# Output projection in 512-column products over two half contractions, with the residual rows loaded during the gates

## The diff under test

The output projection has two jobs for each half of the columns, 512 columns by four of the eight contraction blocks; a token tile's 512 columns stay open in a PSUM bank (banks 0, 1, 2, 4, 5) until the second half contraction. The residual rows and the router weights are loaded at the first `o_mem` job, into an `h_tok` at another offset; the first chunk of the down weights takes its old place. The gain of the norm is multiplied into the router weights once, instead of into each transposed block. Blocks 4 to 7 of the router work are taken per token tile (four transposes and four 128-column products of one tile), each behind its tile's add. VectorE and ScalarE work on 512 columns of a tile at a time.

```diff
--- before.py
+++ after.py
@@ -103,8 +103,8 @@
 
     jobs, steps = [], []
 
-    def job(src, c0, n, kb):
-        jobs.append((src, c0, n, kb))
+    def job(src, c0, n, kb, k0=0):
+        jobs.append((src, c0, n, kb, k0))
         return len(jobs) - 1
 
     def tile(kind, args, j=None):
@@ -223,25 +223,17 @@
                 for i in range(2):
                     tile("gate", (n, 4 * half + 2 * c + i, i), j)
                 steps.append(("end", j))
-    for c in range(4):
-        j = job("out", 256 * c, 256, KB)
-        for t in range(TB):
-            tile("out", (t, c), j)
-        steps.append(("end", j))
-
-        for kb in range(2 * c - 4, 2 * c - 2):
-            if kb >= 0:
-                steps.append(("route", kb))
-        for kb in range(2 * c - 2, 2 * c):
-            if kb >= 0:
-                steps.append(("turn_h", kb))
-    for kb in (4, 5):
-        steps.append(("route", kb))
-    for kb in (6, 7):
-        steps.append(("turn_h", kb))
-    for kb in (6, 7):
-        steps.append(("route", kb))
-
+    beside = {(1, 0, 0): [("turn_h", 0)], (1, 0, 1): [("turn_h", 1), ("route", 0)],
+              (1, 0, 2): [("turn_h", 2), ("route", 1)], (1, 0, 3): [("turn_h", 3), ("route", 2)],
+              (1, 1, 0): [("route", 3)], (1, 1, 1): [("turn_h", 4)], (1, 1, 2): [("route", 4), ("turn_h", 5)],
+              (1, 1, 3): [("route", 5), ("turn_h", 6), ("route", 6), ("turn_h", 7), ("route", 7)]}
+    for half in range(2):
+        for kh in range(2):
+            j = job("out", 512 * half, 512, 4, 4 * kh)
+            for t in range(TB):
+                steps.append(("out", half, kh, t, j))
+                steps += beside.get((half, kh, t), [])
+            steps.append(("end", j))
 
     ordered, queued = [], []
     for n, st in enumerate(steps):
@@ -434,10 +426,10 @@
         gate_s = [at(f"gate_s{i}", [P, S], (200 + 2 * i) * K) for i in range(2)]
         m_hi = at("m_hi", [P, KB, S], 80 * K, F32R)
         m_lo = at("m_lo", [P, KB, S], 176 * K, F32R)
-        h_tok = at("h_tok", [P, TB, D], 0)
+        h_tok = at("h_tok", [P, TB, D], 160 * K)
         hn_t = [at(f"hn_t{i}", [P, S], (192 + 2 * i) * K) for i in range(2)]
-        route_w = at("route_w", [P, KB, N_EXP], 200 * K)
-        junk_h = at("junk_h", [P, 256], 201 * K)
+        route_w = at("route_w", [P, KB, N_EXP], 204 * K)
+        junk_h = at("junk_h", [P, HALF], 200 * K)
         hr_tok = at("hr_tok", [P, TB, D], 80 * K)
 
         logit_t = at("logit_t", [N_EXP, S], 196 * K)
@@ -454,7 +446,7 @@
 
         gu_w = [[at(f"gu_w{i}{c}", [P, 4, FF], off * K) for c, off in enumerate(offs)]
                 for i, offs in enumerate(((16, 112, 128, 144), (96, 48, 64, 80)))]
-        down_w = [at(f"down_w{c}", [P, 4, D], off * K) for c, off in enumerate((160, 32))]
+        down_w = [at(f"down_w{c}", [P, 4, D], off * K) for c, off in enumerate((0, 32))]
         xs_cur = at("xs_cur", [P, D], 178 * K)
         xs_t = at("xs_t", [P, KB, P], 182 * K)
         hidden_t = at("hidden_t", [P, 4, P], 186 * K)
@@ -463,8 +455,8 @@
         ye_hi = at("ye_hi", [P, HALF], 192 * K, F32R)
         ye_lo = at("ye_lo", [P, HALF], 194 * K, F32R)
         one_hot = at("one_hot", [P, S], 196 * K, F32R)
-        tok_row = at("tok_row", [P, S], 204 * K)
-        tok_int = at("tok_int", [P, S], 202 * K, mybir.dt.int32)
+        tok_row = at("tok_row", [P, S], 202 * K)
+        tok_int = at("tok_int", [P, S], 198 * K, mybir.dt.int32)
         fin_g = at("fin_g", [P, D], 178 * K)
         junk_b = at("junk_b", [P, D], 186 * K)
 
@@ -476,7 +468,7 @@
         soft_m = at("soft_m", [P, 4, 2], SM + 1408)
         soft_s = at("soft_s", [P, 4, 2], SM + 1440)
         soft_r = at("soft_r", [P, 4, 2], SM + 1472)
-        h_part = at("h_part", [P, TB, 4], SM + 1152 + 96)
+        h_part = at("h_part", [P, TB, 2], SM + 1152 + 96)
         eps_col = at("eps_col", [P, 1], SM + 1504)
         route_b = at("route_b", [P, N_EXP], SM + 1536)
         gain_rows = at("gain_rows", [GAIN_ROWS, P], 200 * K)
@@ -508,6 +500,7 @@
         pt_done = [sem("pt_done_act"), sem("pt_done_dve")]
         silu_ready, gate_used, merged_hi, merged_lo = sem("silu_ready"), sem("gate_used"), sem("merged_hi"), sem("merged_lo")
         dve_seq = sem("dve_seq")
+        out_mm, out_added, route_scaled = sem("out_mm"), sem("out_added"), sem("route_scaled")
         hsq_done, hsum_ready, hroot_done, hr_ready, hr_stored = (sem(x) for x in ("hsq_done", "hsum_ready", "hroot_done", "hr_ready", "hr_stored"))
         hnt_ps, hnt_ready, routed, tok_ready = sem("hnt_ps"), sem("hnt_ready"), sem("routed"), sem("tok_ready")
         logit_ready, logit_tok, soft_in, soft_exp, aff_ready, aff_ps, top_ready, top_ps, slots_ready = (
@@ -591,17 +584,31 @@
                 return (bank[0], bank[1]) if t == 2 else (bank[5], bank[4])
             return (bank[2], bank[3]) if t % 2 == 0 else (bank[6], bank[7])
 
+        out_job = next(j for j in range(n_jobs) if jobs[j][0] == "out")
+        out_banks = (0, 1, 2, 4, 5, 0, 1, 2)
+
+        def out_step(half, kh, t):
+
+            return 8 * half + 4 * kh + t + 1
+
+        def wait_job(eng, j):
+
+            if j >= out_job:
+                eng.wait_ge(out_mm, 4 * (j - out_job + 1))
+            else:
+                eng.wait_ge(acc_done, job_end[j])
+
         block = ctx.enter_context(nc.Block())
 
 
         @block.sync
         def _(sp):
             def load_job(j):
-                src, c0, n, kb = jobs[j]
+                src, c0, n, kb, k0 = jobs[j]
                 if j >= 2:
                     sp.wait_ge(w_lo_ready, QUARTERS * (j - 1))
                 sp.dma_start(w_view(w_raw[j % 2], j),
-                             w_src[src][:, c0:c0 + n].rearrange("(k p) n -> p k n", p=P)).then_inc(raw_in[j % 2], 16)
+                             w_src[src][P * k0:P * (k0 + kb), c0:c0 + n].rearrange("(k p) n -> p k n", p=P)).then_inc(raw_in[j % 2], 16)
 
             for m in range(MB):
                 sp.dma_start(mem_tok[:, m, :], ins["mem"][0, P * m:P * m + P, :]).then_inc(mem_in[m], 16)
@@ -637,12 +644,11 @@
                 src = ins["w_down"][0, e, c * 512:(c + 1) * 512, :]
                 sp.dma_start(down_w[c][:], src.rearrange("(k p) n -> p k n", p=P)).then_inc(down_in[c], 16)
 
-            out_job = next(j for j in range(n_jobs) if jobs[j][0] == "out")
+            resid_job = next(j for j in range(n_jobs) if jobs[j][0] == "o_mem")
             for j in range(4, n_jobs):
-                if j == out_job + 2:
-
-                    sp.wait_ge(acc_done, last_gate + 1)
-                    sp.wait_ge(gate_used, 3 * KB)
+                if j == resid_job:
+
+                    sp.wait_ge(acc_done, n_phase[1])
                     for t in range(TB):
                         sp.dma_start(h_tok[:, t, :], x_dram[COLS_PER_TILE * t:COLS_PER_TILE * (t + 1)]).then_inc(resid_in, 16)
                     sp.dma_start(route_w[:], ins["w_router"][0].rearrange("(k p) e -> p k e", p=P)).then_inc(route_in, 16)
@@ -656,7 +662,7 @@
             load_gate_up(1, 1, 0)
             sp.wait_ge(w_lo_ready, QUARTERS * n_jobs)
             load_down(0, 1)
-            sp.wait_ge(acc_done, job_end[n_jobs - 2])
+            wait_job(sp, n_jobs - 2)
             load_gate_up(1, 1, 1 + n_jobs % 2)
 
             for t in range(TB):
@@ -767,7 +773,7 @@
                 if q == 0:
                     act.wait_ge(raw_in[j % 2], 16 * (j // 2 + 1))
                     if j >= 2:
-                        act.wait_ge(acc_done, job_end[j - 2])
+                        wait_job(act, j - 2)
                 part = quarters(j, q, end)
                 act.activation(w_hi[j % 2][:, part], w_raw[j % 2][:, part], ACT.Copy).then_inc(w_hi_ready, end - q)
 
@@ -820,7 +826,18 @@
                     act.wait_ge(hnt_ps, kb + 1)
                     if kb >= 2:
                         act.wait_ge(routed, kb - 1)
-                    act.activation(hn_t[kb % 2][:], TR[kb % 2][:], ACT.Copy, scale=gain_t[:, G_FFN + kb:G_FFN + kb + 1]).then_inc(hnt_ready, 1)
+                    act.activation(hn_t[kb % 2][:], TR[kb % 2][:], ACT.Copy).then_inc(hnt_ready, 1)
+                    continue
+                if st[0] == "out":
+
+                    _, half, kh, t, _ = st
+                    if kh == 1:
+                        act.wait_ge(out_added, 4 * half + t + 1)
+                        if n_out > 0:
+                            act.wait_ge(hsq_done, n_out)
+                        n_out += 1
+                        act.activation(junk_h[:], h_tok[:, t, HALF * half:HALF * half + HALF], ACT.Square,
+                                       accum_out=h_part[:, t, half:half + 1]).then_inc(hsq_done, 1)
                     continue
                 if st[0] == "unit":
                     u = unit_at(st, COPY_LAG)
@@ -857,16 +874,6 @@
                 kind, args = st[1], st[2]
                 a = acc_of[n]
                 ps = ACC[bank_of[a]]
-                if kind == "out":
-
-                    t, c = args
```

(88 more changed lines are left out.)

## What the kernel has to compute

```python
merged = (gates[:, :, 0] * (y_na @ w_o_na[l])
          + gates[:, :, 1] * (y_mla @ w_o_mla[l])
          + gates[:, :, 2] * (y_mem @ w_o_mem[l]))
h = h + merged @ w_out[l]                       # 512 x 1024 by 1024 x 1024
h = h + expert_choice_ffn(rmsnorm(h, g_ffn[l]), w_router[l], b_router[l],
                          w_gate[l], w_up[l], w_down[l])
...
def expert_choice_ffn(x, w_router, b_router, w_gate, w_up, w_down):
    cap = EC_FACTOR * s // N_EXPERTS            # 64
    logits = jnp.einsum('bsd,de->bse', x, w_router) + b_router
    aff = jax.nn.softmax(logits, axis=-1)
    g, idx = lax.top_k(aff.transpose(0, 2, 1), cap)
    xs = jax.vmap(lambda xb, ib: xb[ib])(x, idx)
    ...
```

## The kernel as it stood

| | before |
|---|---|
| time, median of 3 runs | 1145.43 us (1143.93 to 1147.77) |
| span of the profiled execution | 1148.4 us |
| TensorE (PE) busy | 986.1 us, 86% |
| VectorE (DVE) busy | 450.0 us, 39% |
| ScalarE (ACT) busy | 316.8 us, 28% |
| DMA moved | 258.99 MB, mean 226 GB/s |
| mean granted TensorE clock | 0.947 |

### Profiler output for the unedited kernel

The page is one execution under the profiler, slowest core; times in us unless marked ns, Lnnn a source line. Parts: engine busy times, 40 slices in busy tenths (PEclk is TensorE's granted clock), DMA queues, the critical chain, the costliest instruction groups (busy, mean ns, idle before and its releaser), DMA issues.

```text
span 1148.4 us, 12804 instructions
## 1 busy us (share of the span) xinstructions
PE 986.1 (86%) x5077; PEld 599.1 (52%) x5077; DVE 450.0 (39%) x773; ACT 316.8 (28%) x579; POOL 42.0 (4%) x39
## 2 busy tenths in 40 slices
PE   4669999996899999999979269999896969889794
PEld 4558966763555888888879123333332323323231
DVE  3322377657676223344431713232322232323134
ACT  5232466554466323323322200110100101000002
POOL 0080000001000000000000000000000000000000
PEclk9889999999999999999989789999898989989898
DMA  9842120011110132332299659999999999999994
GB/s 236 91 139 92 56 92 15 26 40 55 58 53 1 38 110 76 108 110 74 74 300 408 247 215 409 409 409 409 410 409 409 410 409 410 409 410 409 410 409 166
DMA packets 102534, 258.99 MB, mean 226 GB/s; under 512 B 13821, under 2 KB 46490, under 8 KB 102490
## 3 DMA queue, kind: packets, MB, share of 16 engines
q1 hardware_dynamic: 101098, 253.92, 60.6%
q0 software_dynamic: 1152, 4.19, 1.0%
q10 hardware_dynamic: 240, 0.26, 0.1%
HBM read 254.04 MB, written 4.39 MB: 225 GB/s over the span
## 4 chain that ended last, share of the span: by engine, by line
PE 63%; DMA 13%; SPq 10%; DVE 9%; issue 3%; ACT 2%; DVEq 0%; ACTq 0%; POOLq 0%
PE bank L1213 13%; DMA down_w<-in_w_down 11%; PE bank L975 11%; PE bank L976 10%; PE bank L977 10%; PE bank L1237 8%; SPq L634 5%; SPq L628 2%; PE bank L1039 2%; PE bank L997 2%; PE bank L1194 2%; PE bank L1005 2%; DMA h_tok<-in_x 1%; SPq L621 1%; ACT w_hi L772 1%
## 5 line engine op out<-in xcount | busy, mean ns | idle before, releaser
L1213 PE MATMUL bank<-gu_w,xs_t 128*64 128x512 f32 x1024 | 229.8, 597 | 0.0
L1237 PE MATMUL bank<-down_w,hidden_t 128*64 128x512 f32 x512 | 124.7, 643 | 46.3 <-DMA down_w<-in_w_down 39.6
L1266 DVE TENSOR_TENSOR w_lo<-w_raw,w_hi 128x2048 fp32r<-128x2048 f32 (+4 forms) x68 | 94.2, 1389 | 159.4 <-ACT w_hi L772 159.3
L1213 PEld LDWEIGHTS bank<-gu_w,xs_t 128*64 128x64 f32 x1024 | 71.2, 137 | 140.1 <-issue 139.7
L975 PE MATMUL bank<-nt_hi,w_hi 128*128 128x512 f32 (+1 forms) x336 | 136.4, 406 | 3.6 <-DVE nt_lo L1393 1.9
L977 PE MATMUL bank<-nt_hi,w_lo 128*128 128x512 f32 (+1 forms) x336 | 131.4, 391 | 0.0
L976 PE MATMUL bank<-nt_lo,w_hi 128*128 128x512 f32 (+1 forms) x336 | 131.4, 391 | 0.0
L1237 PEld LDWEIGHTS bank<-down_w,hidden_t 128*64 128x64 f32 x512 | 38.1, 148 | 122.5 <-issue 76.0
L1483 DVE TENSOR_TENSOR h_tok<-bank,h_tok 128x512 f32<-128x512 f32 x128 | 79.2, 681 | 25.8 <-PE bank L1194 25.8
L772 ACT ACTIVATE w_hi<-w_raw 128x2048 fp32r<-128x2048 f32 (+4 forms) x68 | 79.5, 1175 | 24.5 <-DMA w_raw<-in_w_mem_kv 15.0
L1500 DVE SCALAR_TENSOR_TENSOR ye_lo<-bank,slot_gain,ye_hi 128x512 fp32r<-128x512 f32 x16 | 12.0, 751 | 182.3 <-ACT ye_hi L955 182.3
(11 more groups left out here) (229 smaller groups left out, 1403.4 us busy)
## 6 DMA issues: line engine op xcount, KB each, us to landing
gu_w<-in_w_gate SPq DMA_DIRECT2D x32, 2048.0 KB, 23.1
gu_w<-in_w_up SPq DMA_DIRECT2D x32, 2048.0 KB, 23.9
down_w<-in_w_down SPq DMA_DIRECT2D x31, 2048.0 KB, 16.7
w_raw<-in_w_in SPq DMA_DIRECT2D x22, 1024.0 KB, 5.2
w_raw<-in_w_mem_kv SPq DMA_DIRECT2D x4, 1024.0 KB, 8.9
w_raw<-in_w_out SPq DMA_DIRECT2D x4, 1024.0 KB, 9.5
x_tok<-in_x SPq DMA_DIRECT2D x4, 512.0 KB, 9.7
w_raw<-in_w_o_na SPq DMA_DIRECT2D x2, 1024.0 KB, 5.1
```

The source lines that it names most:

```text
L1213: last = pe.matmul(bank[m][CAP * hf:CAP * hf + CAP, :], xs_t[:, 4 * c + k, rows], gu_w[i][2 * m + c][:, k, HALF * hf:HALF * hf + HALF], st ...
L1237: last = pe.matmul(bank[4][CAP * hf:CAP * hf + CAP, :], hidden_t[:, k, CAP * c:CAP * c + CAP], down_w[c][:, k, HALF * hf:HALF * hf + HALF] ...
L1266: dve.tensor_tensor(w_lo[j % 2][:, part], w_raw[j % 2][:, part], w_hi[j % 2][:, part].bitcast(F32), ALU.subtract).then_inc(w_lo_ready, end ...
```

## Timing with the edit

The kernel now needs 0.66% less time.

The changed kernel took 1140.3 us (median of 5 runs, 1137.1 to 1141.0) against 1145.7 us for the kernel before beside it (median of 5 runs, 1143.9 to 1149.9): a ratio of 0.9934, 95% interval 0.991 to 0.9959. That is 7.6 us less, with an interval of 4.7 to 10.3 us. On the 1145.4 us stated ahead of the prediction it makes 1137.9 us.

The account below looks back on a forecast made before the run. TensorE was taken to bound the kernel where the change acts. The stage sums to 43.6 + 2.9 + 4.6 + 5.7 = 56.8 us instead of 67.3, 10.5 us less, giving 1135.0 us, between 1131.0 and 1139.5.

Parts of the forecast that it names:

- the late landing: Before the output projection's first add: a 10.3 us landing of residual rows holds it up; loading them during the gates removes the wait.
- The half contraction: Start of the output projection: the first half contraction needs only the first four merged blocks, finished before; no separate size given.
- The width of the products: Output projection: 192 products of 512 columns at 0.227 us take 43.6 us, instead of 46.1 for 384 of 256.
- The tail: From the last output product to the router logits: 5.7 us with the last work per token tile, instead of 8.5.
- The sum: Last gate product to finished logits: 56.8 us instead of 67.3, so 10.5 less, with the whole tail moving by as much.
- The named risk: In the gates: residual rows add 2 MB there, and a delayed weight job could cost a microsecond or two.
- The other side: At the experts: their bytes already set the end, an earlier router gains nothing, time stays 1145 us; within 0.3% given 0.05.

## Afterwards

### Why the prediction was right in the cause and too high in the size

**The cause.** The main cause of the gain is the removed wait for the residual rows. In the kernel before, the rows were issued after the last gate, the last of them landed 10.3 us after its issue and 14.4 us after the last gate product; the three accumulator banks were full before that, and TensorE stood still for 4.6 us. Coming back it ran at a lower granted clock, as the busy time by stretch of the kernel before shows (PE, PEld, DVE, ACT, POOL, clock, DMA share, GB/s):

```profile
580.00:585.00 5.00, 3.03 (x26) 2.82 (x24) 0.00 (x0) 0.00 (x0) 0.00 (x0) 1.00 1.02 235
585.00:590.00 5.00, 2.33 (x11) 2.33 (x12) 1.08 (x3) 1.53 (x6) 0.00 (x0) 0.64 1.13 281
```

A product of 256 columns then took 0.21 us instead of 0.12 (chain of the kernel before: start us, us, what):

```profile
587.19 0.43 DVE h_tok L1423
587.67 0.58 PE bank L975
588.25 0.21 PE bank L976
...
593.16 0.21 PE bank L975
593.37 0.12 PE bank L976
```

0.21 us for 256 columns fits the lower level of 1.2 GHz, 0.12 the upper one of 2.4 GHz. TensorE stood idle when the clock fell, and the clock rose again after 25 products. Wait and slow products together cost 7.3 us, measured by loading the rows and the small router weights early in the kernel before and leaving its products and their order alone: the stage from the last gate product to the finished logits fell from 67.3 to 60.0 us, and the time to 0.9946 of before (interval 0.9919 to 0.9972). The forecast named the late landing and the 8.9 busy us of 15 at a clock of 0.88 beside it as what would vanish, and that held: the same stretch is busy for 15.0 us at 1.00. It put no price of its own on the wait; it added up the stage after the change from its products and took the difference. The Trainium skill ("TensorE: Matmul & The Clock Gate", section "HAM oscillation — how this bites in real kernels") says that a wait for a transfer can throttle the clock, so that the work behind it starts at half rate; the trace agrees, with 0.21 us beside 0.12.

**What it misjudged in the cause.** The forecast gave the gain to the early loading. The wait has two remedies in this change, and either is enough: with the new products and the rows loaded late, as before, the stage took 58.4 us, against 58.1 with both and 60.0 with early rows alone. With five banks open, each holding 512 columns of a tile, TensorE needs no add before an estimated 24.5 us of products (108 at 0.227 us), and the late rows landed 15.0 us after the last gate product; with three banks of 256 columns it stopped after 10.2 us. The timed ratios of the three, 0.9943, 0.9934 and 0.9946, do not tell them apart; their stages do.

**The half contraction.** That the first job would not need the last merged block held: the 1.5 us that TensorE waited for `m_lo` in the kernel before, and still with early rows alone, is gone. Wait and slow clock (7.3) and this (1.5) leave 0.5 of the 9.3 us for everything else: width of the products, switches, order of the router work.

**The width of the products.** Forecast: 43.6 us for 192 products of 512 columns instead of 46.1 for 384 of 256. They took 0.227 us each at first, as forecast, and 0.23 to 0.24 later. Missed was the switch: where an output product follows directly behind a router product, it takes 0.43 us instead of 0.23, four times, or 0.8 us. The stretch of the products took 52.3 us against the 51.1 forecast; the other 0.4 us are the slightly slower products and router products of 0.96 to 0.98 us instead of 0.91. The Trainium skill ("TensorE: Matmul & The Clock Gate", section "Back-to-back issue gap") gives N / 2.4 + 2.5 ns for an isolated product of N columns, an estimate of 109 and 216 ns by that page; here, in a stream with weight loads between, the spacing is 120 and 227 ns, and the measurement decides. Both make two narrow products dearer than one wide one, by 2.5 ns by the page's formula and by 13 ns here.

**The tail.** Forecast 5.7 us from the last product to the logits, measured 5.8, against 8.5 before. In the kernel before, more stood behind the last product than blocks 6 and 7: six router products (in its chain, L1061 x4 is two of them) and four transposed groups, against three and two in the changed one. The forecast's sum also held the work that this order moves ahead of the last product, so it did not suffer; but the shorter tail is no gain by itself. With the router work of blocks 4 to 7 taken by block over all tiles behind the last product, the tail took 7.3 us and the stretch ahead was 2.1 us shorter, so the whole stage took 57.4 us.

**The sum and its passage to the end.** Forecast 56.8 us for the stage, measured 58.1 and 57.9: 9.3 us gained in the first profiles instead of 10.5, with 0.8 us of the difference from the switches. (Six groups at 0.5 us are 3.0 and five products at 0.9 are 4.5, where the sum has 2.9 and 4.6; the two slips cancel.) The prediction then let this pass to the end undiminished. That is nearly right: with half of the top-k rounds left out, the stretch from the logits to the experts was 8.5 to 9.0 us shorter, and the time fell by 8.0 us. In the first two profiles, though, the experts took 1.6 us longer after the change and the stretch ahead of them 0.6 us longer. Part of this is scatter of the granted clock: TensorE comes to the experts from some 20 us of near idleness, and the moment at which the clock rises differs, 1.3 to 4.0 us after the experts' first product, so that the first 64 products took 14.6 to 16.0 us in eight profiles, with 478.0 to 480.2 us to the end in the same order. But the four profiles with the old output projection have the four lowest values and the four with the new one the four highest, 1.1 us apart in the mean, so that part of it may come from the change; no run decides this. From the last gate product to the end of the span, two profiles each, the kernel before took 575.7 and 576.6 us, the changed one 568.7 and 568.5: 7.6 us less in the mean, the same as the 7.6 us of the timed ratio.

**The time.** Forecast 1135.0 with 1131.0 to 1139.5. By the ratio the time is 1137.9 us, inside the range; the median of the five runs, 1140.3, lies 0.8 us above it. What the forecast had wrong is the size: 10.5 us was forecast, 7.6 measured. 1.2 us of it are the stage's products and switches. The rest, 1.7 us, has no shown cause: the stage of the kernel before itself varied from 66.4 to 67.6 us, the stretches behind it as said, and the timed gain is known only to 4.7 to 10.3 us. The named risk, a weight job delayed by the rows in the gates, did not show: the last 1000 products up to the end of the gates took 212.3 to 212.5 us in all eight profiles, with the rows in that stretch or not.

**The other side.** The rival was that the experts' bytes already set the end and an earlier router gains nothing. It is refuted as a forecast: with four of the eight top-k rounds left out, the experts start sooner and the time falls by 8.0 us (interval 5.3 to 10.9). But the bytes do set the pace of the experts, as two stretches of the kernel before show:

```profile
660.00:670.00 10.00, 1.98 (x10) 1.85 (x10) 3.04 (x12) 0.00 (x0) 1.12 (x1) 0.50 0.18 52
694.40:720.40 26.00, 25.14 (x128) 9.38 (x126) 8.69 (x14) 2.11 (x4) 0.94 (x1) 1.00 1.03 409
```

From 694 to 1120 us the DMA engines moved 409 to 410 GB/s at a share of 1.03. Ahead of the experts they nearly paused, at 52 GB/s. In the kernel before, the queue of weight loads waited 26.2 us for the experts' first products to free a buffer and issued the next load at 674.8 us, 4.4 us after the experts' start. So everything behind the pause moves with their start.

### What to carry to other kernels

Where an add waits for a late operand, count the accumulator banks: a wait of this kind vanishes when the operand comes early, and as well when the accumulators can stay open until it has come. Price such a wait with the slower products behind it, here 4.6 us of standing and 2.7 us of slow clock in one profile, 4.9 and 1.5 in another. Work that is moved from the tail in between products takes TensorE's time there, plus a switch; here it gained nothing.

### What was unexpected of the hardware

The part ahead of the change, in which all eight profiles run the same instructions up to the loading of the residual rows, ended at 566.6 to 576.1 us. The spread arises early: from 50 to 75 us TensorE was busy 14.4 us in the first profile of before and 17.8 us in the kernel with early rows, at mean clocks of 0.85 and 0.93. The last 1000 products ahead of that point took 212.3 to 212.5 us in all eight. The spread is as large as the whole effect of the change, which is why two single spans compare badly; from the last gate product on, the spans of one kernel agree within 0.9 us. What makes the start vary was not looked into.

The moment of the rise of the clock differs from execution to execution: 25 slow products behind the wait in the first profile of before, 12 in the second, with a stage of 67.3 and 66.4 us. The Trainium skill ("TensorE: Matmul & The Clock Gate", section "What's actually happening") says that the point of transition varies from run to run; the trace agrees, with these two counts.

A product of 512 columns directly behind a router product takes 0.43 us, others 0.23. The router products have weights of 16 columns, the output products 128; that the load of the larger weights is exposed there would fit, but was not tested. The trace of the changed kernel points that way: behind a router product the load and its product start together (both at 599.51 us), where between output products the load starts 0.23 us ahead.
